# Attention with its 2048 keys in two units of 1024, products and turns alternating, and the exponential between the two high copies

## The chip, the cores and the metric

One NeuronCore of one Trainium2 chip runs the whole program. The metric is the device time of one execution in microseconds (us), less being better. A profiled execution gives a trace of every engine beside it.

## What is computed

The program is one encoder layer for two requests, a "sample" of 2048 tokens and a "prompt" of 512, with a width of 1024. A projection feeds two groups of heads: a bidirectional RWKV-7 recurrence and an attention with 8 query heads and 2 key-value heads of 64; then come an output projection and an expert-choice layer of 16 experts. The change touches the attention:

```
q = axial_rope(rms_norm(q, q_norm)); k = axial_rope(rms_norm(k, k_norm))
s = einsum(q, k) * (1 / sqrt(64))
p = softmax(s, axis=-1)
out = einsum(p, v)
```

There is no mask: each of the 2048 (512) queries sees all keys of its own request.

## The kernel before

The stages follow each other: `attention_inputs` (L91, norms, projection, rotary embedding; it leaves queries in memory and keys `KT` and values `VS` on the chip), `attention` (L416) for the sample with `n_tiles = 16` (name "sa"), `attention` for the prompt with `n_tiles = 4` ("pa"), then recurrence, routing and experts. Every engine has its own queue, a program written out by hand that runs in order; engines meet by semaphores (`wait_ge`, `then_inc`).

In `attention` a step (t, h) is a tile t of 128 queries and a head h, and `steps` (L457) runs through 8 heads of each tile. `back(t, h, n)` is the head n steps earlier, so a step of an engine works on several heads at once. The keys of a head are cut into `nb` parts of 512: 4 for the sample, 1 for the prompt. For one head:

- `score` (L607, TensorE): per part two matmuls of 128x512 into a bank `pS[k]` (high and low part of the keys, with a query that is stacked in both halves). It waits until the exponential of the same part of the last head has read the bank (L613).
- `top_of` (L565, VectorE): the maximum of each part, then of the four, then times -SCALE into `nm` (L572, L574).
- `exps` (L511, ScalarE): the exponential of a part, with its sum in `den` by an accumulator read that follows it as an instruction of its own.
- `total` (L582, VectorE): the sum of the four sums and its reciprocal; GpSimd (L505) then multiplies all 2048 probabilities by it.
- `turn` (L622, TensorE): four 128x128 transposes of a part into one of two banks `pT`; it waits until the bank's last content was read (`lo`, L627).
- `high` (L518, ScalarE) copies the turned part into `ph`, rounded, and `low` (L576, VectorE) puts the rest, `pT - ph`, into `pl`.
- `product` (L633, TensorE): values times `ph` and `pl`, for two heads at once, 256 columns; 16 matmuls a step. The first product of a pair of heads waits for all lows of both (L640).
- `evacuate` (L526, ScalarE), the fold matmul (L674, TensorE) and `finish` (L533, ScalarE) run once for a pair of heads and bring the output out; SP stores it (L473) and loads queries (L469).

Within a step of the sample the orders are, with h-2 the head two steps back:

- TensorE (L652): turn 2 of h-3, score 0, turn 3 of h-3, scores 1 and 2, turn 0 of h-2, score 3, turn 1 of h-2, the 16 products of h-4, the fold of h-6.
- ScalarE (L543): exponentials 0 and 1, high 2 and 3 of h-2, exponentials 2 and 3, high 0 and 1 of h-1, evacuate of h-5, finish of h-6.
- VectorE (L589): maxima 0 and 1, low 2 and 3 of h-3, maxima 2 and 3 and the small ones, total of h-1, low 0 and 1 of h-2.

For the prompt a step has one part of everything: on ScalarE exponential, high, evacuate of h-5 and finish of h-6.

Of the kernel before, what the change touches and what calls it, by code (L numbers as in the profile page):

```python
# [90 lines left out]
def attention_inputs(nc, x, norm1, w_in, q_norm, k_norm, rope, xT_hi, xT_lo, qT, KT, VS):  # L91
# [3 lines left out]
    with ExitStack() as ctx:  # L95
# [37 lines left out]
                 " a_sq a_hss a_hsd a_hrs a_qn a_qg a_rotA a_qc a_qr a_hi a_lo a_vhi a_vlo"  # L133
# [146 lines left out]
        def _(dve):  # L280
# [5 lines left out]
            dve.wait_ge(s["a_gain"], 16 * (1 + NH))  # L286
            dve.sem_inc(s["a_qn"], 2)
# [128 lines left out]
def attention(nc, qT, KT, VS, mixT, first_tile, n_tiles, name):  # L416
# [5 lines left out]

    nb = n_tiles // 4
    nk = n_tiles * P
    key0 = first_tile * P
    LAG = 7
    with ExitStack() as ctx:
# [4 lines left out]
        mx = sb(name + "mx", [P, 2, nb])  # L432
        top = sb(name + "top", [P, 2])
        nm = sb(name + "nm", [P, 2])
        prob = sb(name + "prob", [P, 4, nk])
        den = sb(name + "den", [P, 2, nb])
        dsum = sb(name + "dsum", [P, 2])
        rden = sb(name + "rden", [P, 2])
        ph = sb(name + "ph", [P, 2, n_tiles, 2, P], F32R)
# [3 lines left out]
        pS = [ps(f"{name}pS{k}") for k in range(nb)]  # L443
        pT = [ps(f"{name}pT{k}") for k in range(2)]
        pO = [ps(f"{name}pO{k}") for k in range(2)]
        s = sems("id q0 q1 qfree score mx nm exp ds rd norm tr hi lo pv osb fold oout st0 st1 seen", name + "_")
# [21 lines left out]
        def _(sp):  # L468
# [13 lines left out]
            with sp.Fori(0, n_tiles - 1) as t:  # L482
                for g in range(KVH):
                    sp.wait_ge(s["qfree"], KVH * t + g + 1)
                    load(t + 1, g)
                store(t)
# [4 lines left out]
        @block.gpsimd  # L491
        def _(pool):
            identity(nc, pool, identf[:], s["id"])
            pool.memset(fold[:], 0.0).then_inc(s["id"], 1)
            pool.wait_ge(s["id"], 3)
            for h in range(2):
                pool.affine_select(out=fold[:], in_=fold[:], compare_op=ALU.not_equal, fill=1.0, base=-HD * h,
                                   pattern=[[-1, HD]], channel_multiplier=1).then_inc(s["id"], 1)
                pool.wait_ge(s["id"], 4 + h)

            def step(t, h):
                if live(t):
                    pool.wait_ge(s["rd"], head(t, h) + 1)
                    pool.sem_inc(s["seen"], 1)
                    pool.tensor_scalar(prob[:, h % 4, :], prob[:, h % 4, :], rden[:, h % 2:h % 2 + 1], 1.0, ALU.mult, ALU.mult).then_inc(s["norm"], 1)  # L505

            steps(pool, step)

        @block.scalar
        def _(act):  # L510
            def exps(t, h, k):  # L511
                if live(t):
                    if k == 0:
                        act.wait_ge(s["nm"], head(t, h) + 1)
                    act.activation(prob[:, h % 4, k * 512:(k + 1) * 512], pS[k][:], ACT.Exp, bias=nm[:, h % 2:h % 2 + 1],  # L515
                                   scale=SCALE, accum_out=den[:, h % 2, k:k + 1]).then_inc(s["exp"], 1)
# [26 lines left out]
            def step(t, h):  # L543
                before = back(t, h, 1)
                exps(t, h, 0)
                if nb > 1:
                    exps(t, h, 1)
                    high(*back(t, h, 2), 2)
                    high(*back(t, h, 2), 3)
                    exps(t, h, 2)  # L550
                    exps(t, h, 3)
                    high(*before, 0)
                    high(*before, 1)
                    evacuate(*back(t, h, 5))
                    finish(*back(t, h, 6))
                else:
                    high(*before, 0)
                    evacuate(*back(t, h, 5))
                    finish(*back(t, h, 6))
# [4 lines left out]
        def _(dve):  # L564
            def top_of(t, h, k):  # L565
                if live(t):
                    dve.wait_ge(s["score"], nb * head(t, h) + k + 1)
                    ins = dve.tensor_reduce(mx[:, h % 2, k:k + 1], pS[k][:], AX.X, ALU.max)  # L568
                    if k == nb - 1:
                        ins.then_inc(s["mx"], 1)  # L570
                        dve.wait_ge(s["mx"], 2 * head(t, h) + 1)
                        dve.tensor_reduce(top[:, h % 2:h % 2 + 1], mx[:, h % 2, :], AX.X, ALU.max).then_inc(s["mx"], 1)  # L572
                        dve.wait_ge(s["mx"], 2 * head(t, h) + 2)
                        dve.tensor_scalar(nm[:, h % 2:h % 2 + 1], top[:, h % 2:h % 2 + 1], -SCALE, None, ALU.mult).then_inc(s["nm"], 1)  # L574
# [7 lines left out]
            def total(t, h):  # L582
                if live(t):
                    dve.wait_ge(s["exp"], nb * (head(t, h) + 1))
                    dve.tensor_reduce(dsum[:, h % 2:h % 2 + 1], den[:, h % 2, :], AX.X, ALU.add).then_inc(s["ds"], 1)
                    dve.wait_ge(s["ds"], head(t, h) + 1)
                    dve.reciprocal(rden[:, h % 2:h % 2 + 1], dsum[:, h % 2:h % 2 + 1]).then_inc(s["rd"], 1)  # L587

            def step(t, h):  # L589
                before = back(t, h, 2)  # L590
                top_of(t, h, 0)
                if nb > 1:
                    top_of(t, h, 1)
                    low(*back(t, h, 3), 2)
                    low(*back(t, h, 3), 3)
                    top_of(t, h, 2)
                    top_of(t, h, 3)
                total(*back(t, h, 1))
                low(*before, 0)
                if nb > 1:  # L600
                    low(*before, 1)
# [4 lines left out]
        def _(pe):  # L606
            def score(t, h, k):  # L607
                if live(t):
                    if k == 0 and h % GH == 0:
                        pe.wait_ge(s[f"q{h // GH}"], 16 * (t + 1))  # L610
                    tb, hb = back(t, h, 1)
                    if live(tb):
                        pe.wait_ge(s["exp"], nb * head(tb, hb) + k + 1)  # L613
                    for p in range(2):
                        mm = pe.matmul(pS[k][:], q[:, h // GH, h % GH, :], KT[:, 2 * (h // GH) + p, key0 + k * 512:key0 + (k + 1) * 512],  # L615
                                       start=(p == 0), stop=(p == 1))
                    mm.then_inc(s["score"], 1)
                    if k == nb - 1 and h % GH == GH - 1:
                        pe.wait_ge(s["score"], nb * (head(t, h) + 1))
                        pe.sem_inc(s["qfree"], 1)  # L620

            def turn(t, h, k):  # L622
                if live(t):
                    if k == 0:
                        pe.wait_ge(s["norm"], head(t, h) + 1)
# [26 lines left out]
            def step(t, h):  # L652
                turning, summing = back(t, h, 2), back(t, h, 4)
                if nb == 1:
                    score(t, h, 0)
                    turn(*turning, 0)
                    product(*summing, 0)
                else:
                    late = back(t, h, 3)
                    turn(*late, 2)  # L660
                    score(t, h, 0)
                    turn(*late, 3)
                    score(t, h, 1)
                    score(t, h, 2)
                    turn(*turning, 0)
                    score(t, h, 3)
                    turn(*turning, 1)
                    for k in range(nb):
                        product(*summing, k)
# [1837 lines left out]
```

## Time and profile before

| what | value |
|---|---|
| median of 3 runs | 5370.54 us |
| lowest, highest | 5363.93, 5373.64 us |
| profiled execution, its own time | 5393.33 us |
| its span in the trace | 5391.5 us |
| mean granted clock of TensorE | 0.928 of 2.4 GHz |
| busy over the span: TensorE, VectorE, ScalarE, GpSimd | 81%, 58%, 39%, 20% |
| sample attention, first to last exponential | 335.0 to 1235.1 us |
| prompt attention, first to last exponential | 1260.5 to 1354.1 us |

The busy shares are of the whole span, in which the stages have different limits; a stage is read by itself, from its own stretch of the trace. A row of a timeline is one instruction, or several of one kind in a row (x4), with the start, the duration, and in brackets the time in which the engine stood idle before it and which engine's result ended that. Instructions of one engine overlap a little, so the time that one takes from an engine is read from start to start.

### The profile page before, as it was taken

To read this page: it belongs to the slowest core of one execution; us is meant where nothing else is said; L and a number is where in the kernel's file an instruction comes from. 1 tells how busy PE (TensorE), PEld (TensorE's weight loads), DVE (VectorE), ACT (ScalarE), POOL (GpSimd) and SP (SyncE) were. 2 spreads that over 40 slices of the span, in tenths; PEclk is the share of its full clock that TensorE was granted. 3 is DMA by queue.
4 is the path that set the end of the run, shared out by engine and by line. 5 is a ranking of instruction groups with operands and counts; after the bars stand their busy time and mean duration, and the time that the engine had idled before them with its cause. 6 is when DMAs were issued, how large, how long until landed. Compare 5 with 4: busy or idle time off the path is not lost. (4 is left out here: it accounts for less than half of the span.)

```text
span 5391.5 us, 144326 instructions
## 1 busy us (share of the span) xinstructions
PE 4389.7 (81%) x61318; PEld 3987.2 (74%) x61318; DVE 3113.5 (58%) x6054; ACT 2088.0 (39%) x4040; POOL 1069.9 (20%) x829
## 2 busy tenths in 40 slices
PE   5878888886688876777777768871399999999998
PEld 5756666664687875766767766651399999999998
DVE  6867777775688883444444445556644444444443
ACT  3347777774455551111111112220143343434433
POOL 4432222222133342110001212210101011010100
PEclk9989999999899998998999889995599999999999
DMA  7810000000433322122121124430255555555553
GB/s 159 157 46 13 16 13 14 15 12 24 154 122 134 132 102 97 52 62 60 53 62 56 57 70 142 152 112 0 67 161 170 164 163 166 162 168 167 166 162 105
DMA packets 496719, 526.60 MB, mean 98 GB/s; under 512 B 74224, under 2 KB 434672, under 8 KB 496240
## 3 DMA queue, kind: packets, MB, share of 16 engines
q1 hardware_dynamic: 390256, 413.95, 24.0%
q10 hardware_dynamic: 92480, 62.93, 5.0%
q0 software_dynamic: 13504, 42.30, 3.5%
q8 instruction: 427, 7.00, 0.5%
q14 instruction: 52, 0.43, 0.0%
HBM read 372.12 MB, written 146.99 MB: 96 GB/s over the span
## 5 line engine op out<-in xcount | busy, mean ns | idle before, releaser
L2339 DVE TENSOR_TENSOR g_wlo<-g_raw,g_whi 128x2048 fp32r<-128x2048 f32 x192 | 439.1, 2287 | 129.8 <-ACT g_whi L2301 129.8
L615 PE MATMUL sapS<-KT,saq 128*128 128x512 f32 x1024 | 369.2, 443 | 122.9 <-ACT saprob L515 115.0
L2301 ACT ACTIVATE g_whi<-g_raw 128x2048 fp32r<-128x2048 f32 x192 | 366.0, 1906 | 245.4 <-DMA g_raw<-expert_w_gate 245.4
L568 DVE TENSOR_REDUCE samx<-sapS 128x1 f32<-128x512 f32 x512 | 352.8, 689 | 184.4 <-PE sapS L615 179.1
L2406 PE MATMUL g_pD<-g_whi,g_hh 128*128 128x256 f32 (+1 forms) x1536 | 437.9, 285 | 0.6
L2406 PE MATMUL g_pD<-g_whi,g_hl 128*128 128x256 f32 (+1 forms) x1536 | 429.3, 279 | 0.0
L2406 PE MATMUL g_pD<-g_wlo,g_hh 128*128 128x256 f32 (+1 forms) x1536 | 429.0, 279 | 0.0
L523 ACT ACTIVATE saph<-sapT 128x512 fp32r<-128x512 f32 x512 | 305.7, 598 | 226.4 <-PE sapT L630 219.7
L505 POOL TENSOR_SCALAR saprob<-saprob,sarden 128x2048 f32<-128x2048 f32 x128 | 254.5, 1988 | 655.4 <-DVE sarden L587 655.4
L1116 PE MATMUL c_pP<-c_xh,c_whi 128*128 128x258 f32 x1120 | 335.4, 299 | 46.5 <-DMA c_gup<-g_lora_up 27.9
L515 ACT ACTIVATE saprob<-sapS,sanm 128x512 f32<-128x512 f32 x512 | 345.9, 686 | 9.7 <-DVE sanm L574 9.6
L1474 PE MATMUL d_pP<-d_zy,d_pm 64*64 64x32 f32 x6400 | 286.6, 232 | 57.6 <-issue 57.2
L1474 PE MATMUL d_pP<-d_zy,d_br 64*64 64x32 f32 x6400 | 287.4, 228 | 54.0 <-issue 53.7
L579 DVE TENSOR_TENSOR sapl<-sapT,saph 128x512 fp32r<-128x512 f32 x512 | 326.8, 680 | 5.7 <-ACT saph L523 5.6
L1116 PE MATMUL c_pP<-c_xh,c_wlo 128*128 128x258 f32 x1120 | 324.8, 290 | 0.0
L1116 PE MATMUL c_pP<-c_xl,c_whi 128*128 128x258 f32 x1120 | 324.4, 290 | 0.0
L1417 DVE TENSOR_TENSOR d_pm<-d_pP,d_beside 128x128 f32<-128x128 f32 x400 | 114.4, 289 | 356.3 <-PE d_pP L1474 355.9
L630 PE MATMUL sapT<-saidentf,saprob 128*128 128x128 f32 x2048 | 311.7, 275 | 9.3 <-DVE sapl L579 4.5
L2399 PE MATMUL g_pG<-g_xh,g_whi 128*128 128x320 f32 x1024 | 315.9, 309 | 0.9 <-DVE g_xl L2344 0.9
L2399 PE MATMUL g_pU<-g_xh,g_whi 128*128 128x320 f32 x1024 | 315.9, 308 | 0.0
L2399 PE MATMUL g_pU<-g_xl,g_whi 128*128 128x320 f32 x1024 | 315.8, 308 | 0.0
L2399 PE MATMUL g_pG<-g_xh,g_wlo 128*128 128x320 f32 x1024 | 315.8, 308 | 0.0
(386 smaller groups left out, 13887.0 us busy)
## 6 DMA issues: line engine op xcount, KB each, us to landing
g_raw<-expert_w_gate SPq DMA_DIRECT2D x64, 1024.0 KB, 5.0
g_raw<-expert_w_up SPq DMA_DIRECT2D x64, 1024.0 KB, 5.1
g_raw<-expert_w_down SPq DMA_DIRECT2D x64, 1024.0 KB, 5.0
ops<-c_ops SPq DMA_DIRECT2D x40, 1024.0 KB, 4.0
d_bd<-ops SPq DMA_DIRECT2D x80, 512.0 KB, 4.0
c_xh<-xT_hi SPq DMA_DIRECT2D x10, 1032.0 KB, 5.6
c_xl<-xT_lo SPq DMA_DIRECT2D x10, 1032.0 KB, 8.4
x_in<-x SPq DMA_DIRECT2D x20, 512.0 KB, 7.9
```

The costliest lines, as they stand in the source:

```text
L515: act.activation(prob[:, h % 4, k * 512:(k + 1) * 512], pS[k][:], ACT.Exp, bias=nm[:, h % 2:h % 2 + 1], scale=SCALE, accum_out=den[:, h % ...
L523: act.activation(ph[:, h // 2 % 2, 4 * k:4 * k + 4, h % 2, :], pT[(nb * h + k) % 2][:].rearrange("p (c t) -> p c t", c=4), ACT.Copy).then_ ...
L568: ins = dve.tensor_reduce(mx[:, h % 2, k:k + 1], pS[k][:], AX.X, ALU.max)
L579: dve.tensor_tensor(pl[:, h // 2 % 2, 4 * k:4 * k + 4, h % 2, :], pT[(nb * h + k) % 2][:].rearrange("p (c t) -> p c t", c=4), ph[:, h // 2 ...
L615: mm = pe.matmul(pS[k][:], q[:, h // GH, h % GH, :], KT[:, 2 * (h // GH) + p, key0 + k * 512:key0 + (k + 1) * 512], start=(p == 0), stop=( ...
L630: mm = pe.transpose(pT[(nb * h + k) % 2][:, c * P:(c + 1) * P], prob[:, h % 4, m * P:(m + 1) * P], identf[:])
L1116: mm = pe.matmul(pP[g % 3][:, 0:TB + 2], w[:, c, m * P:(m + 1) * P], x[:, i % 2, c, :], start=(c == 0 and a == 0), stop=(c == DC - 1 and a ...
L1474: mm = pe.matmul(out(halves[1 - h if cross else h]), l(halves[h]), r(halves[h]), start=first, stop=last)
L2301: act.activation(w_hi[:, Q % NBUF, :, :], raw[:, Q % NRAW, :, :], ACT.Copy).then_inc(s["g_hi"], 1)
L2339: dve.tensor_tensor(w_lo[:, Q % NBUF, :, :], raw[:, Q % NRAW, :, :], w_hi[:, Q % NBUF, :, :].bitcast(F32), ALU.subtract).then_inc(s["g_lo" ...
L2399: mm = pe.matmul(out[:, 0:CAP], w[:, b, d, k * P:(k + 1) * P], x[:, e % 2, d, :], start=(d == 0 and i == 0), stop=(d == DC - 1 and i == 2))
L2406: mm = pe.matmul(pD[k][0:n, 0:WB], x[:, d, k * P:k * P + n], w[:, b, d, :], start=(d == 0 and i == 0), stop=(d == DC - 1 and i == 2))
```

## The change

Keys are taken in `NU` units of `UW` keys: two units of 1024 for the sample (`NB = 2` parts of 512 each), one of 512 for the prompt. A unit lies in two neighbouring banks; its score is four matmuls, its reduction and its exponential are one instruction each.

- The gain of the queries' norm is multiplied once by -SCALE (in `attention_inputs`), so the scores come out negated and scaled, and a minimum is the negated maximum. `top_of` is that minimum and goes into `nm` directly; the exponential has scale -1.
- Each unit's exponential uses the unit's own maximum. `common` takes the minimum of the two, `shares` the exponential of the difference; `total` weighs the two sums with the shares and gives a factor for each unit (`rate`), and GpSimd multiplies each unit by its own.
- TensorE's step: for each unit its score, then product and turn alternating, two of each; all turns are of h-2.
- ScalarE's step: for each unit high, exponential, high, with both highs of h-2; evacuate, now of h-6, after the first unit; shares and finish at the end.
- VectorE's step: for each unit the minimum, then total of h-1 (first unit) or common (second unit), then two lows of h-2.
- SP waits for the count of scores before it loads queries; TensorE's wait for its own last score of four heads and the semaphore for it are gone.

The diff, cut to its core (left out: the declarations of tiles and semaphores):

```
             dve.wait_ge(s["a_gain"], 16 * (1 + NH))
+            dve.tensor_scalar(qk_gain[:, 0:QH, :], qk_gain[:, 0:QH, :], -SCALE, None, ALU.mult).then_inc(s["a_scale"], 1)
+            dve.wait_ge(s["a_scale"], 1)
...
-    nb = n_tiles // 4
+    NU = 2 if n_tiles > 4 else 1
+    NB = n_tiles // (4 * NU)
+    nb = NU * NB
     nk = n_tiles * P
+    UW = nk // NU
     key0 = first_tile * P
...
-        pS = [ps(f"{name}pS{k}") for k in range(nb)]
+        pS = [ps(f"{name}pS{u}", (P, NB, 512)) for u in range(NU)]
...
             with sp.Fori(0, n_tiles - 1) as t:
                 for g in range(KVH):
-                    sp.wait_ge(s["qfree"], KVH * t + g + 1)
+                    sp.wait_ge(s["score"], NU * (head(t, 0) + GH * (g + 1)))
                     load(t + 1, g)
...
-                    pool.wait_ge(s["rd"], head(t, h) + 1)
+                    pool.wait_ge(s["rate"], head(t, h) + 1)
                     pool.sem_inc(s["seen"], 1)
-                    pool.tensor_scalar(prob[:, h % 4, :], prob[:, h % 4, :], rden[:, h % 2:h % 2 + 1], 1.0, ALU.mult, ALU.mult).then_inc(s["norm"], 1)
+                    for u in range(NU):
+                        keys = slice(u * UW, (u + 1) * UW)
+                        pool.tensor_scalar(prob[:, h % 4, keys], prob[:, h % 4, keys], rate[:, h % 2, u:u + 1], 1.0, ALU.mult, ALU.mult).then_inc(s["norm"], 1)
...
-            def exps(t, h, k):
+            def exps(t, h, u):
                 if live(t):
-                    if k == 0:
-                        act.wait_ge(s["nm"], head(t, h) + 1)
-                    act.activation(prob[:, h % 4, k * 512:(k + 1) * 512], pS[k][:], ACT.Exp, bias=nm[:, h % 2:h % 2 + 1],
-                                   scale=SCALE, accum_out=den[:, h % 2, k:k + 1]).then_inc(s["exp"], 1)
+                    act.wait_ge(s["nm"], NU * head(t, h) + u + 1)
+                    act.activation(prob[:, h % 4, u * UW:(u + 1) * UW], pS[u][:].rearrange("p k n -> p (k n)"), ACT.Exp, bias=nm[:, h % 2, u:u + 1],
+                                   scale=-1.0, accum_out=den[:, h % 2, u:u + 1]).then_inc(s["exp"], 1)
+
+            def shares(t, h):
+
+                if live(t):
+                    act.wait_ge(s["nmin"], head(t, h) + 1)
+                    act.activation(share[:, h % 2, :], nm[:, h % 2, :], ACT.Exp, bias=nmin[:, h % 2:h % 2 + 1], scale=-1.0).then_inc(s["share"], 1)
...
             def step(t, h):
-                before = back(t, h, 1)
-                exps(t, h, 0)
-                if nb > 1:
-                    exps(t, h, 1)
-                    high(*back(t, h, 2), 2)
-                    high(*back(t, h, 2), 3)
-                    exps(t, h, 2)
-                    exps(t, h, 3)
-                    high(*before, 0)
-                    high(*before, 1)
-                    evacuate(*back(t, h, 5))
-                    finish(*back(t, h, 6))
-                else:
-                    high(*before, 0)
-                    evacuate(*back(t, h, 5))
-                    finish(*back(t, h, 6))
+                turning = back(t, h, 2)
+                for u in range(NU):
+                    for k in range(NB):
+                        if k == NB - 1:
+                            exps(t, h, u)
+                        high(*turning, NB * u + k)
+                    if u == 0:
+                        evacuate(*back(t, h, 6))
+                if NU > 1:
+                    shares(t, h)
+                finish(*back(t, h, 6))
...
-            def top_of(t, h, k):
+            def top_of(t, h, u):
                 if live(t):
-                    dve.wait_ge(s["score"], nb * head(t, h) + k + 1)
-                    ins = dve.tensor_reduce(mx[:, h % 2, k:k + 1], pS[k][:], AX.X, ALU.max)
-                    if k == nb - 1:
-                        ins.then_inc(s["mx"], 1)
-                        dve.wait_ge(s["mx"], 2 * head(t, h) + 1)
-                        dve.tensor_reduce(top[:, h % 2:h % 2 + 1], mx[:, h % 2, :], AX.X, ALU.max).then_inc(s["mx"], 1)
-                        dve.wait_ge(s["mx"], 2 * head(t, h) + 2)
-                        dve.tensor_scalar(nm[:, h % 2:h % 2 + 1], top[:, h % 2:h % 2 + 1], -SCALE, None, ALU.mult).then_inc(s["nm"], 1)
+                    dve.wait_ge(s["score"], NU * head(t, h) + u + 1)
+                    dve.tensor_reduce(nm[:, h % 2, u:u + 1], pS[u][:].rearrange("p k n -> p (k n)"), AX.X, ALU.min).then_inc(s["nm"], 1)
+
+            def common(t, h):
+                if live(t):
+                    dve.wait_ge(s["nm"], NU * (head(t, h) + 1))
+                    dve.tensor_reduce(nmin[:, h % 2:h % 2 + 1], nm[:, h % 2, :], AX.X, ALU.min).then_inc(s["nmin"], 1)
...
             def total(t, h):
                 if live(t):
-                    dve.wait_ge(s["exp"], nb * (head(t, h) + 1))
-                    dve.tensor_reduce(dsum[:, h % 2:h % 2 + 1], den[:, h % 2, :], AX.X, ALU.add).then_inc(s["ds"], 1)
+                    dve.wait_ge(s["exp"], NU * (head(t, h) + 1))
+                    if NU == 1:
+                        dve.reciprocal(rate[:, h % 2, :], den[:, h % 2, :]).then_inc(s["rate"], 1)
+                        return
+                    dve.wait_ge(s["share"], head(t, h) + 1)
+                    dve.tensor_tensor(part[:, h % 2, :], den[:, h % 2, :], share[:, h % 2, :], ALU.mult).then_inc(s["part"], 1)
+                    dve.wait_ge(s["part"], head(t, h) + 1)
+                    dve.tensor_reduce(dsum[:, h % 2:h % 2 + 1], part[:, h % 2, :], AX.X, ALU.add).then_inc(s["ds"], 1)
                     dve.wait_ge(s["ds"], head(t, h) + 1)
                     dve.reciprocal(rden[:, h % 2:h % 2 + 1], dsum[:, h % 2:h % 2 + 1]).then_inc(s["rd"], 1)
+                    dve.wait_ge(s["rd"], head(t, h) + 1)
+                    dve.tensor_scalar(rate[:, h % 2, :], share[:, h % 2, :], rden[:, h % 2:h % 2 + 1], None, ALU.mult).then_inc(s["rate"], 1)
...
             def step(t, h):
-                before = back(t, h, 2)
-                top_of(t, h, 0)
-                if nb > 1:
-                    top_of(t, h, 1)
-                    low(*back(t, h, 3), 2)
-                    low(*back(t, h, 3), 3)
-                    top_of(t, h, 2)
-                    top_of(t, h, 3)
-                total(*back(t, h, 1))
-                low(*before, 0)
-                if nb > 1:
-                    low(*before, 1)
+                turning = back(t, h, 2)
+                for u in range(NU):
+                    top_of(t, h, u)
+                    if u == 0:
+                        total(*back(t, h, 1))
+                    elif NU > 1:
+                        common(t, h)
+                    for k in range(NB):
+                        low(*turning, NB * u + k)
...
-            def score(t, h, k):
+            def score(t, h, u):
                 if live(t):
...
                     if live(tb):
-                        pe.wait_ge(s["exp"], nb * head(tb, hb) + k + 1)
-                    for p in range(2):
-                        mm = pe.matmul(pS[k][:], q[:, h // GH, h % GH, :], KT[:, 2 * (h // GH) + p, key0 + k * 512:key0 + (k + 1) * 512],
-                                       start=(p == 0), stop=(p == 1))
+                        pe.wait_ge(s["exp"], NU * head(tb, hb) + u + 1)
+                    for k in range(NB):
+                        keys = key0 + u * UW + k * 512
+                        for p in range(2):
+                            mm = pe.matmul(pS[u][:, k, :], q[:, h // GH, h % GH, :], KT[:, 2 * (h // GH) + p, keys:keys + 512],
+                                           start=(p == 0), stop=(p == 1))
                     mm.then_inc(s["score"], 1)
-                    if k == nb - 1 and h % GH == GH - 1:
-                        pe.wait_ge(s["score"], nb * (head(t, h) + 1))
-                        pe.sem_inc(s["qfree"], 1)
...
-                    if k == 0:
-                        pe.wait_ge(s["norm"], head(t, h) + 1)
+                    if k % NB == 0:
+                        pe.wait_ge(s["norm"], NU * head(t, h) + k // NB + 1)
                     if nb * h + k >= 2 or live(t - 1):
                         pe.wait_ge(s["lo"], nb * head(t, h) + k - 1)
...
             def step(t, h):
                 turning, summing = back(t, h, 2), back(t, h, 4)
-                if nb == 1:
-                    score(t, h, 0)
-                    turn(*turning, 0)
-                    product(*summing, 0)
-                else:
-                    late = back(t, h, 3)
-                    turn(*late, 2)
-                    score(t, h, 0)
-                    turn(*late, 3)
-                    score(t, h, 1)
-                    score(t, h, 2)
-                    turn(*turning, 0)
-                    score(t, h, 3)
-                    turn(*turning, 1)
-                    for k in range(nb):
-                        product(*summing, k)
+                for u in range(NU):
+                    score(t, h, u)
+                    for k in range(NB):
+                        product(*summing, NB * u + k)
+                        turn(*turning, NB * u + k)
```

## Rows read from the trace of the kernel before

**Rows 1.** Stages (sample, prompt): length, busy us by engine, granted clock, DMA
```profile
900.00:1200.00 300.00, 260.73 (x1734) 208.84 (x1734) 236.94 (x506) 225.29 (x549) 84.17 (x43) 1.00 0.05 13
1300.00:1330.00 30.00, 20.46 (x114) 14.00 (x113) 19.11 (x65) 15.55 (x41) 6.91 (x10) 1.00 0.13 37
```

**Rows 2.** Sample attention, tile saprob: duration min/median/max, first and last start
```profile
L505 POOL TENSOR_SCALAR saprob<-saprob,sarden x128: 1973/1987/2000, 341.2 to 1236.5; 128x2048 f32<-128x2048 f32 x128
```

**Rows 3.** Prompt attention, tile of probabilities: GpSimd's row
```profile
L505 POOL TENSOR_SCALAR paprob<-paprob,parden x32: 691/691/693, 1264.1 to 1355.5; 128x512 f32<-128x512 f32 x32
```

**Rows 4.** Waits, 600 to 1200 us: for whom, total us, times, longest
```profile
PE sapS L615 <- ACT saprob L515: 74.6, 84, 0.9
```

**Rows 5.** Timeline of TensorE, 800 to 815 us: start, duration, instruction, idle before it
```profile
807.49 0.60 PE L630 MATMUL sapT<-saidentf,saprob 128*128 128x128 f32 x4
807.85 0.71 PE L615 MATMUL sapS<-KT,saq 128*128 128x512 f32 x2
808.40 0.60 PE L630 MATMUL sapT<-saidentf,saprob 128*128 128x128 f32 x4
...
810.35 0.73 PE L615 MATMUL sapS<-KT,saq 128*128 128x512 f32 x2 [0.89 <-ACT saprob L515]
...
812.18 0.36 PE L647 MATMUL sapO<-saph,VS 128*128 128x256 f32 x1
...
814.24 0.65 PE L674 MATMUL sapO<-sao_sb,safold 128*64 128x256 f32 x2
```

**Rows 6.** Timeline of ScalarE, 800 to 815 us
```profile
809.03 0.60 ACT L523 ACTIVATE saph<-sapT 128x512 fp32r<-128x512 f32 x1 [0.31 <-PE sapT L630]
809.53 0.68 ACT L515 ACTIVATE saprob<-sapS,sanm 128x512 f32<-128x512 f32 x1
810.10 0.20 ACT L515 ACTIVATION_READ_ACCUMULATOR saprob<-sapS,sanm 128x1 f32 x1
810.19 0.69 ACT L515 ACTIVATE saprob<-sapS,sanm 128x512 f32<-128x512 f32 x1
```

**Rows 7.** Timeline of VectorE, 800 to 815 us
```profile
803.16 1.28 DVE L579 TENSOR_TENSOR sapl<-sapT,saph 128x512 fp32r<-128x512 f32 x2
804.36 1.41 DVE L568 TENSOR_REDUCE samx<-sapS 128x1 f32<-128x512 f32 x2
...
808.60 0.69 DVE L568 TENSOR_REDUCE samx<-sapS 128x1 f32<-128x512 f32 x1 [1.00 <-PE sapS L615]
```

**Rows 8.** VectorE by line and shape: busy us, mean ns, idle before
```profile
L2339 DVE TENSOR_TENSOR g_wlo<-g_raw,g_whi 128x2048 fp32r<-128x2048 f32 x192 | 439.1, 2287 | 129.8 <-ACT g_whi L2301 129.8
L568 DVE TENSOR_REDUCE samx<-sapS 128x1 f32<-128x512 f32 x512 | 352.8, 689 | 184.4 <-PE sapS L615 179.1
```

**Rows 9.** Timeline of the sample attention's first step
```profile
334.61 0.16 DVE L572 TENSOR_REDUCE satop<-samx 128x1 f32<-128x4 f32 x1
334.80 0.15 DVE L574 TENSOR_SCALAR sanm<-satop 128x1 f32<-128x1 f32 x1
334.99 0.69 ACT L515 ACTIVATE saprob<-sapS,sanm 128x512 f32<-128x512 f32 x1 [6.59 <-DVE sanm L574]
```

**Rows 10.** Groups of ScalarE by line and shape
```profile
L2301 ACT ACTIVATE g_whi<-g_raw 128x2048 fp32r<-128x2048 f32 x192 | 366.0, 1906 | 245.4 <-DMA g_raw<-expert_w_gate 245.4
```

**Rows 11.** Timeline of the prompt attention, 1290 to 1300 us
```profile
1291.54 0.38 ACT L531 ACTIVATE pao_sb<-papO 128x256 f32<-128x256 f32 x1
...
1291.97 0.65 PE L674 MATMUL papO<-pao_sb,pafold 128*64 128x256 f32 x2 [0.56 <-ACT pao_sb L531]
...
1292.64 0.73 PE L615 MATMUL papS<-KT,paq 128*128 128x512 f32 x2
1293.41 0.69 DVE L568 TENSOR_REDUCE pamx<-papS 128x1 f32<-128x512 f32 x1 [0.94 <-PE papS L615]
...
1294.33 0.60 ACT L523 ACTIVATE paph<-papT 128x512 fp32r<-128x512 f32 x1 [1.75 <-PE papT L630]
...
1294.96 0.69 DVE L579 TENSOR_TENSOR papl<-papT,paph 128x512 fp32r<-128x512 f32 x1 [0.23 <-ACT paph L523]
```

More of the change, by code:

```diff
@@ L132, in attention_inputs @@
         s = sems("a_id a_const a_gain a_wl0 a_wl1 a_wl2 a_wl3 a_whi a_wlo0 a_wlo1 a_x0 a_x1 a_cs0 a_cs1 a_ss a_sd a_rs a_xn a_tr a_xh a_xl a_proj a_q"
-                 " a_sq a_hss a_hsd a_hrs a_qn a_qg a_rotA a_qc a_qr a_hi a_lo a_vhi a_vlo"
+                 " a_sq a_hss a_hsd a_hrs a_qn a_qg a_rotA a_qc a_qr a_hi a_lo a_vhi a_vlo a_scale"
                  " a_rtr a_qo a_qs0 a_qs1 a_ko a_st0 a_st1 a_zero a_xfree a_csfree")
@@ L431, in attention @@
         q = sb(name + "q", [P, 2, GH, P], F32R)
-        mx = sb(name + "mx", [P, 2, nb])
-        top = sb(name + "top", [P, 2])
-        nm = sb(name + "nm", [P, 2])
+        nm = sb(name + "nm", [P, 2, NU])
+        nmin = sb(name + "nmin", [P, 2])
+        share = sb(name + "share", [P, 2, NU])
+        part = sb(name + "part", [P, 2, NU])
         prob = sb(name + "prob", [P, 4, nk])
-        den = sb(name + "den", [P, 2, nb])
+        den = sb(name + "den", [P, 2, NU])
         dsum = sb(name + "dsum", [P, 2])
         rden = sb(name + "rden", [P, 2])
+        rate = sb(name + "rate", [P, 2, NU])
         ph = sb(name + "ph", [P, 2, n_tiles, 2, P], F32R)
@@ L442, in attention @@
         o_out = sb(name + "o_out", [HD, 2, 2 * P])
-        pS = [ps(f"{name}pS{k}") for k in range(nb)]
+        pS = [ps(f"{name}pS{u}", (P, NB, 512)) for u in range(NU)]
         pT = [ps(f"{name}pT{k}") for k in range(2)]
         pO = [ps(f"{name}pO{k}") for k in range(2)]
-        s = sems("id q0 q1 qfree score mx nm exp ds rd norm tr hi lo pv osb fold oout st0 st1 seen", name + "_")
+        s = sems("id q0 q1 score nm nmin exp share part ds rd rate norm tr hi lo pv osb fold oout st0 st1 seen", name + "_")
         block = ctx.enter_context(nc.Block())
@@ L606, in _ @@
         def _(pe):
-            def score(t, h, k):
+            def score(t, h, u):
                 if live(t):
-                    if k == 0 and h % GH == 0:
+                    if u == 0 and h % GH == 0:
                         pe.wait_ge(s[f"q{h // GH}"], 16 * (t + 1))
```

## The prediction

> **What bounds the kernel now.** The change lies in the two attention stages, so I read the stages first, then one step closely. In the stage table the sample attention (2048 keys) shows TensorE busy 87%, VectorE 79%, ScalarE 75% of the stretch, at granted clock 1.00 [rows 1]: no engine is full. GpSimd normalises one head per step, and its 128 instructions start from 341.2 to 1236.5 us, so a step takes 895.3 / 127 = 7.05 us [rows 2]. The prompt attention (512 keys) gives 91.4 / 31 = 2.95 us [rows 3].
>
> The list of waits over 600 us (85 steps) has TensorE waiting 74.6 us in 84 waits for an exponential, 0.89 us each [rows 4]. In TensorE's order of work that wait stands ahead of the third score [rows 5]: score 2 of a head needs the bank that the last head's exponential 2 reads, and ScalarE has that exponential behind a high copy of turned probabilities, which had to wait for turn 3. The reader is to see at 809.03 to 810.30 us on ScalarE: copy, exponential, accumulator read [rows 6], and 0.05 us later, at 810.35, score 2 on TensorE. Around the wait TensorE is packed: a turn 0.36 us (807.49 to 807.85), a score of two matmuls 0.55 us (807.85 to 808.40), 16 products 2.06 us (812.18 to 814.24) [rows 5]. VectorE idles 1.00 us a step, ahead of the first maximum [rows 7]. So now TensorE's own order sets the step, with one wait in it; VectorE and ScalarE have slack.
>
> **The change, part by part.** The new step needs its own bound. I look for a ring of waits that goes through the queues in their new order.
>
> VectorE's queue per unit u is: minimum of 1024, small ones, low 2u, low 2u+1. ScalarE's is: high 2u, exponential u, high 2u+1. High 2u+1 stands behind the exponential, the exponential waits for the minimum, low 2u+1 waits for high 2u+1, and the next minimum is queued behind low 2u+1. This ring closes on itself, with no buffer in it that could give slack, and is gone through twice a step. Before, maxima of two parts stood together and the lows behind them belonged to copies issued earlier, so nothing like it was there.
>
> Its price, term by term:
> - Minimum of 1024. No row shows it. A reduction of 512 takes 0.689 us; a VectorE pass goes from 0.689 at 512 to 2.287 at 2048, 1.04 ns an element [rows 8]. So 0.689 + 512 x 1.04 ns = 1.22 us. Below: 1024 x 1.04 ns alone, 1.07, if the fixed part went; above: 1.38, two whole ones of today. I take 1.22, since nothing but the width differs.
> - VectorE to ScalarE: 334.80 + 0.15 to 334.99, 0.04 us [rows 9].
> - Exponential of 1024. The 512 one holds ScalarE 0.57 us until its accumulator read starts, and the next instruction starts 0.09 later (809.53, 810.10, 810.19) [rows 6]. A copy of 2048 takes 1.906 against 0.60 at 512, 0.85 ns an element [rows 6, 10], so 512 more cost 0.44: 0.57 + 0.44 + 0.09 = 1.10 us to the next start. Bounds: not less; more by 0.13 if a copy, other than an exponential, waits until the 0.20 us read has ended.
> - High copy 0.60, ScalarE to VectorE 0.03 (1294.33 + 0.60 to 1294.96) [rows 11], and from the low's start to the next VectorE start 0.60 (two lows from 803.16, the next maximum at 804.36) [rows 7].
>
> Sum: 1.22 + 0.04 + 1.10 + 0.60 + 0.03 + 0.60 = 3.59 us a unit, 7.18 a step.
>
> What lies beside this ring is covered: total's four dependent small instructions (about 0.19 each, the spacing of 334.61 and 334.80 [rows 9], 0.76 us) and low 2u (0.60) fit in the 1.74 us between the minimum's end and the start of low 2u+1; common (0.2) likewise. The share's small exponential stands behind the last high copy, where ScalarE is free for the next minimum's 1.22 us. GpSimd does two passes instead of one, under two extra waits; nothing queued there is due until the next step. If that cover went, total would add up to 0.8 us a step. On SP the query load waits for the score count itself; it is one load for four heads, with four steps to land in, so nothing. TensorE no longer waits for its own scores before signalling a free query buffer; that is inside the 7.05, and the new sum doesn't contain it. The evacuation of an output goes one step later; the fold after it has the rest of the step. Scaling the query gain by -1/8 costs one small VectorE instruction in the first stage, under 1 us, beside weight loads; it replaces the small scaling of every head.
>
> Second, the products move from the step's end to right behind score 0. The first product of a pair of heads waits for all lows of both heads, and the last of them, low 3 of the step before, is the last thing VectorE did. Behind that wait TensorE has turn 0, and ScalarE's high 0 waits for turn 0, ahead of exponential 0. This meets every second step. Count from the minimum's start: low 3 began 0.60 earlier and ends at 0.08; product 0 starts at 0.13 (0.05 across, as above); four products at 2.06 / 16 each take 0.51; turn 0 starts at 0.64, ends 0.60 later [rows 5]; high 0 at 1.27, and the exponential 0.50 behind it (809.03 to 809.53 [rows 6]) at 1.77. It could have begun at 1.26. So 0.51 us more in every second step. Bounds: nothing, if lows run ahead; 0.65 if the first of the products takes longer after a stop. I take 0.51, worked out of the rows.
>
> Mean step: 7.18 + 0.26 = 7.44 us; 128 x (7.44 - 7.05) = +50 us.
>
> TensorE's work is no bound: per unit a score of four matmuls at most 1.10, eight products 1.03, two turns 0.72; twice that and half a fold (0.67, 1291.97 to 1292.64 [rows 11]) is 6.03 us. Nor does its larger idle share speak for a lower clock: the prompt attention has it busy 68% at granted clock 1.00 [rows 1].
>
> Prompt attention: one unit, with high and exponential in the order exponential, high. The ring is 0.69 + 0.04 + 0.66 + 0.60 + 0.03 + 0.60 = 2.62 us. But the evacuation comes in the same step as its fold, behind high. In every second step the next score waits for it on TensorE's queue: from high, 0.50 to the evacuation, 0.38 of it, 0.05, fold 0.67, then 0.77 from score to reduction (1292.64 to 1293.41) [rows 11], 2.37 where the ring takes 1.23: 3.76. Mean 3.19 against 2.95 [rows 3]: 32 x 0.24 = +8 us; bounds, nothing and the evacuation's whole delay in every step, +26. Filling and draining of the stages: nothing, 5 us either way.
>
> Sum: +58 us. The profiled execution took 5393.3 us, 22.8 over the median of the runs shown (5370.5) and 19.7 over their highest. It would be 5451 after; against the median 5428.5, and I forecast 5428.
>
> **The rivals.**
> (a) TensorE still sets the step, and the 0.89 us wait simply goes. For it: it is the busiest engine, and VectorE (four fixed parts saved) and ScalarE both get less work. The place is TensorE's order, the price 6.03 against 7.05: 128 x -1.02 = -131 us, with the prompt +8: 5248. It decides only if a unit's ring takes under 3.0 us, and the change is faster at all only under 3.5. Against it: the ring's rows add up to 3.59. The Trainium skill (Perfetto Trace Analysis, Identifying the Most-Contended Engine) says to judge by occupancy and to relieve the engine with the most. By that rule this change, which takes work off the second and third busiest, would be a gain of some kind; the trace does not agree that occupancy limits here, since none reaches 90% [rows 1].
> (b) The ring alone, without the 0.51: lows run ahead of the products. 7.18: +17 and +8, 5395. For it: only half of the steps have the wait. Against: VectorE does low 3 last, whatever the rest does.
> (c) The copy waits for the accumulator read: 0.13 more a unit, 7.70 a step, +83 and +8: 5461. For it: no row shows a copy behind an exponential without another wait. Against: an exponential does not wait so.
>
> **How the numbers follow.** Forecast (ring and product wait) 0.62, (c) 0.18, (b) 0.09, (a) or something between it and no change 0.11. About 0.2% (11 us) is what a measurement of this kernel can tell from no change. Faster: 0.09, most of (a). Same: 0.06, the rest of (a) and (b) with a minimum near 1.07, which takes up to 38 us off. Slower: 0.85. The range reaches from (b) less 15 of those 38, 5380, to (c) with the upper first product (0.14 in 64 steps, 9 us) and 5 us of filling, 5475; (a) lies outside.
>
> **What would show it.** Right: a step of 7.3 to 7.6 us on GpSimd; no wait of a score for an exponential; the minimum 1.22 us and never idle before it; VectorE idle before the second low of each unit, released by ScalarE's high copy; ScalarE idle before the exponential, released by the minimum, in odd steps, and before high 0, released by a turn, in even steps; TensorE waiting before the first product of a pair for a low. Wrong: a step of 6.0 to 6.5 with TensorE without gaps, or a minimum well under 1.2 us.

## The result and the profile after

The changed kernel takes 5447.1 us (median of 4 runs, 5440.1 to 5451.6) against 5369.8 for the kernel before: a ratio of 1.0144, 95% interval 1.0126 to 1.0161, so 77 us slower. The profiled execution took 5451.6 us, 4.5 over its median, where the one of before lay 23.6 over its own; so the spans differ by 58 us only (5449.9 against 5391.5), and 58.4 + 23.6 - 4.5 = 77.5 is the difference of the medians again.

The tile of probabilities of the sample gives the mean step; GpSimd now makes two passes for a head, so the last start is of a second pass, about 1.1 us behind the first of that head:

```profile
L513 POOL TENSOR_SCALAR saprob<-saprob,sarate x256: 1109/1120/1142, 335.9 to 1303.0; 128x1024 f32<-128x1024 f32 x128
```

(1303.0 - 335.9 - 1.1) / 127 = 7.61 us a step, against 7.05 [rows 2]: 127 x 0.56 = +71 us. (The expectations below speak of 7.65: that is counted from the third step on, by the starts of exponentials.) The prompt's row is:

```profile
L513 POOL TENSOR_SCALAR paprob<-paprob,parate x32: 691/692/692, 1331.3 to 1427.2; 128x512 f32<-128x512 f32 x32
```

95.9 / 31 = 3.09 against 2.95 [rows 3], +4.5 us. The two come to 75.6 us, 2 short of the 77. That the spans differ by less has its place behind the attention, in stages that the change leaves alone: from the last normalisation of the prompt to the end they took 4036.0 us in the profiled execution of before (1355.5 to 5391.5) and 4022.7 in that of after (1427.2 to 5449.9).

VectorE's timeline shows the ring. The columns are as in [rows 7]:

```profile
803.48 1.22 DVE L576 TENSOR_REDUCE sanm<-sapS 128x1 f32<-128x1024 f32 x1
...
805.32 0.68 DVE L586 TENSOR_TENSOR sapl<-sapT,saph 128x512 fp32r<-128x512 f32 x1
806.45 0.69 DVE L586 TENSOR_TENSOR sapl<-sapT,saph 128x512 fp32r<-128x512 f32 x1 [0.45 <-ACT saph L536]
807.06 1.22 DVE L576 TENSOR_REDUCE sanm<-sapS 128x1 f32<-128x1024 f32 x1
...
810.04 0.69 DVE L586 TENSOR_TENSOR sapl<-sapT,saph 128x512 fp32r<-128x512 f32 x1 [0.93 <-ACT saph L536]
810.65 1.21 DVE L576 TENSOR_REDUCE sanm<-sapS 128x1 f32<-128x1024 f32 x1
...
814.40 0.69 DVE L586 TENSOR_TENSOR sapl<-sapT,saph 128x512 fp32r<-128x512 f32 x1 [1.00 <-ACT saph L536]
815.48 1.23 DVE L576 TENSOR_REDUCE sanm<-sapS 128x1 f32<-128x1024 f32 x1 [0.39 <-PE sapS L629]
```

From minimum to minimum: 803.48, 807.06, 810.65, so 3.58 and 3.59 us, and then 815.48, 4.83 later. The minimum never waits in the first three, and the second low of each unit waits for a high copy (0.45 and 0.93 us). ScalarE in the same stretch:

```profile
804.73 1.12 ACT L522 ACTIVATE saprob<-sapS,sanm 128x1024 f32<-128x1024 f32 x1 [0.79 <-DVE sanm L576]
805.74 0.19 ACT L522 ACTIVATION_READ_ACCUMULATOR saprob<-sapS,sanm 128x1 f32 x1
805.83 0.59 ACT L536 ACTIVATE saph<-sapT 128x512 fp32r<-128x512 f32 x1
...
808.31 1.12 ACT L522 ACTIVATE saprob<-sapS,sanm 128x1024 f32<-128x1024 f32 x1 [0.96 <-DVE sanm L576]
809.32 0.19 ACT L522 ACTIVATION_READ_ACCUMULATOR saprob<-sapS,sanm 128x1 f32 x1
809.42 0.59 ACT L536 ACTIVATE saph<-sapT 128x512 fp32r<-128x512 f32 x1
...
812.07 0.60 ACT L536 ACTIVATE saph<-sapT 128x512 fp32r<-128x512 f32 x1 [1.88 <-PE sapT L641]
812.57 1.11 ACT L522 ACTIVATE saprob<-sapS,sanm 128x1024 f32<-128x1024 f32 x1
```

The exponential waits for the minimum (0.79, 0.96 us), and the copy starts 0.09 us behind the start of the accumulator read: the ring. At 812.07 it is the other way round: high 0 waited 1.88 us for a turn, and the exponential came only behind it, though its minimum had been done at 810.65 + 1.21 = 811.86. TensorE says why:

```profile
807.80 1.19 PE L629 MATMUL sapS<-KT,saq 128*128 128x512 f32 x4
810.86 0.38 PE L658 MATMUL sapO<-saph,VS 128*128 128x256 f32 x1 [1.88 <-DVE sapl L586]
811.08 0.28 PE L658 MATMUL sapO<-sapl,VS 128*128 128x256 f32 x1
811.20 0.28 PE L658 MATMUL sapO<-saph,VS 128*128 128x256 f32 x1
...
811.44 0.60 PE L641 MATMUL sapT<-saidentf,saprob 128*128 128x128 f32 x4
811.79 0.45 PE L658 MATMUL sapO<-saph,VS 128*128 128x256 f32 x1
812.03 0.42 PE L658 MATMUL sapO<-sapl,VS 128*128 128x256 f32 x1
812.25 0.41 PE L658 MATMUL sapO<-saph,VS 128*128 128x256 f32 x1
...
812.68 1.05 PE L641 MATMUL sapT<-saidentf,saprob 128*128 128x128 f32 x4
813.38 2.06 PE L629 MATMUL sapS<-KT,saq 128*128 128x512 f32 x4
```

The first product of a pair stood 1.88 us for a low (810.04 + 0.69 = 810.73), with turn 0 at 811.44 behind it. And from 811.79 on products start 0.22 us apart instead of 0.12 (811.08 to 811.20), and the score of four takes 2.06 us instead of 1.19: the granted clock, 1.00 before, is 0.50 from 812 to 815 us, 1.2 instead of 2.4 GHz, after the stop. Not every stop does this: the trace of the sample has 59 of 1.8 to 2.1 us ahead of a pair's first product, and the clock fell 28 times. The stage table of the later sample attention says the same, with the clock third from the end:

```profile
900.00:1200.00 300.00, 256.74 (x1599) 218.81 (x1598) 223.61 (x432) 193.85 (x391) 86.61 (x78) 0.94 0.04 13
```

0.94 where it had been 1.00 [rows 1]. The list of waits over the same 600 us as in [rows 4]:

```profile
ACT saph L536 <- PE sapT L641: 145.9, 137, 2.5
DVE sapl L586 <- ACT saph L536: 135.1, 174, 1.0
PE sapO L658 <- DVE sapl L586: 76.6, 39, 2.0
...
ACT saprob L522 <- DVE sanm L576: 64.1, 79, 1.0
```

TensorE's wait for an exponential is gone from it, and in its place stand the four waits of the ring and of the pair's first product. (ScalarE's wait for a turn was there before, 144.7 us, but in 297 waits of 0.8 us at most instead of 137 of up to 2.5.)

### The profile page after: what moved, and what is told of

It reads as the page before. It is cut to its first block and busy times, and to the rows that moved or that the text cites. A ratio compares the mean times of both kernels' runs of the same rounds, so it can differ in the third digit from the quotient of the medians.

```text
span 5449.9 us, 144050 instructions
## 1 busy us (share of the span) xinstructions
PE 4436.7 (81%) x61317; PEld 4068.1 (75%) x61318; DVE 3117.4 (57%) x5831; ACT 2042.3 (37%) x3656; POOL 1099.0 (20%) x957
## 5 line engine op out<-in xcount | busy, mean ns | idle before, releaser
L586 DVE TENSOR_TENSOR sapl<-sapT,saph 128x512 fp32r<-128x512 f32 x512 | 353.7, 691 | 228.3 <-ACT saph L536 223.3
L513 POOL TENSOR_SCALAR saprob<-saprob,sarate 128x1024 f32<-128x1024 f32 x256 | 284.1, 1122 | 693.6 <-DVE sarate L602 693.6
L658 PE MATMUL sapO<-saph,VS 128*128 128x256 f32 x1024 | 305.3, 319 | 126.3 <-DVE sapl L586 126.3
L641 PE MATMUL sapT<-saidentf,saprob 128*128 128x128 f32 x2048 | 336.2, 290 | 17.6 <-DVE sapl L586 17.1
L629 PE MATMUL sapS<-KT,saq 128*128 128x512 f32 x1024 | 320.5, 437 | 10.6 <-DMA saq<-qT 8.0
L522 ACT ACTIVATE saprob<-sapS,sanm 128x1024 f32<-128x1024 f32 x256 | 285.0, 1113 | 112.7 <-DVE sanm L576 112.4
L658 PEld LDWEIGHTS sapO<-saph,VS 128*128 128x128 f32 x1024 | 203.2, 198 | 163.5 <-DVE sapl L586 119.1
L576 DVE TENSOR_REDUCE sanm<-sapS 128x1 f32<-128x1024 f32 x256 | 311.3, 1216 | 14.9 <-PE sapS L629 14.3
```

The source lines that it names most:

```text
L576: dve.tensor_reduce(nm[:, h % 2, u:u + 1], pS[u][:].rearrange("p k n -> p (k n)"), AX.X, ALU.min).then_inc(s["nm"], 1)
L586: dve.tensor_tensor(pl[:, h // 2 % 2, 4 * k:4 * k + 4, h % 2, :], pT[(nb * h + k) % 2][:].rearrange("p (c t) -> p c t", c=4), ph[:, h // 2 ...
L629: mm = pe.matmul(pS[u][:, k, :], q[:, h // GH, h % GH, :], KT[:, 2 * (h // GH) + p, keys:keys + 512], start=(p == 0), stop=(p == 1))
L641: mm = pe.transpose(pT[(nb * h + k) % 2][:, c * P:(c + 1) * P], prob[:, h % 4, m * P:(m + 1) * P], identf[:])
L658: mm = pe.matmul(pO[p][:, 0:2 * P], VS[:, first_tile + m, h // GH, :], r[:, p, m, :, :].rearrange("p h t -> p (h t)"), start=(m == 0 and i ...
```

## The experiments

Six kernels, each an edit of the changed one. The kernel before ran beside them: 5389.8 us for the first four and 5385.0 for the last two, so all are compared by their ratio to it. Mean steps of the sample are worked out from the row of GpSimd, as above.

| kernel | ratio to before (95%) | step, us | granted clock, 900 to 1050 us |
|---|---|---|---|
| changed kernel | 1.0144 (1.0126 to 1.0161) | 7.61 | 0.94 |
| turn before product | 1.0014 (1.0004 to 1.0024) | 7.13 | 1.00 |
| exponential last | 0.9817 (0.9801 to 0.9834) | 6.24 | 1.00 |
| score twice | 1.0103 (1.0085 to 1.0120) | 7.44 | 1.00 |
| exponential first | 1.0359 (1.0342 to 1.0377) | 8.48 | 0.95 |
| both edits, prompt's evacuation | 0.9716 (0.9697 to 0.9735) | 5.96 | 1.00 |
| minimum first | 1.0343 (1.0323 to 1.0362) | 8.51 | 1.00 |

### Turn before product

```
-                        product(*summing, NB * u + k)
                         turn(*turning, NB * u + k)
+                        product(*summing, NB * u + k)
```

> TensorE's step takes turn before product in each part, nothing else moves. Theory A (the ring of minimum, exponential, second high copy and low, 3.58 us a unit, plus the wait of the first product of a pair in every second step, which stands ahead of turn 0): turn 0 no longer stands behind that wait, so the extra in every second step goes, and the mean step of the sample falls from 7.65 to 7.16 to 7.25 us, 51 to 62 us of the whole: 5385 to 5396 us, still over the kernel before. If the clock still falls in TensorE's stop and makes turn 1 late: 7.35, about 5409. Rival B (alternating products and turns costs TensorE time in itself): the number of changes between them is the same, so 5440 to 5455.

Measured: 5397.7 us, ratio 1.0014. The step, and the stage table with the clock at 1.00:

```profile
L513 POOL TENSOR_SCALAR saprob<-saprob,sarate x256: 1114/1123/1142, 336.4 to 1243.0; 128x1024 f32<-128x1024 f32 x128
```

```profile
900.00:1050.00 150.00, 135.66 (x861) 106.84 (x859) 118.38 (x231) 104.40 (x211) 46.21 (x43) 1.00 0.04 12
```

(1243.0 - 336.4 - 1.1) / 127 = 7.13 us: the bare ring, twice 3.58, in every step but the first few, which have no turns yet. Expected was 0.3 to 0.5% over the kernel before; it is 0.14% (0.04 to 0.24), hardly to be told from no change. The wait of the first product, and what the clock took behind it, were 1.30% of the time, some 70 us of the 77. Rival B falls: the alternation itself stayed.

### Exponential last

```
                     for k in range(NB):
-                        if k == NB - 1:
+                        if NU == 1:
                             exps(t, h, u)
                         high(*turning, NB * u + k)
+                    if NU > 1:
+                        exps(t, h, u)
```

> For the sample the exponential of a unit goes behind both high copies; units, products and turns stay. Theory A: the low no longer waits for an exponential, the ring is open, and TensorE sets the step: 12.0 us of work for two steps plus a stop of 0.7 at the pair's first product, 6.35 a step: 127 x -1.30 = -165 us, 5282, some 1.6% under the kernel before. Rival B (the alternation costs TensorE) or rival C (the long units themselves are what costs): a step of 7.0 or more, 5365 us or more.

Measured: 5290.6 us, ratio 0.9817.

```profile
L513 POOL TENSOR_SCALAR saprob<-saprob,sarate x256: 1117/1125/1144, 336.6 to 1130.5; 128x1024 f32<-128x1024 f32 x128
```

```profile
900.00:1050.00 150.00, 144.00 (x982) 124.64 (x980) 136.16 (x265) 118.94 (x240) 52.81 (x49) 1.00 0.05 16
```

6.24 us a step, near the 6.35 expected, and TensorE is busy 96% of the stretch. Units, products and turns are those of the changed kernel: so neither the long units nor the alternation made it slow, but the place of the exponential ahead of a high copy. With the ring open the change is a gain of 1.8%.

### Score twice

```
-                    for k in range(NB):
+                    for k in list(range(NB)) * (2 if NU > 1 and u == 0 and h % 2 == 0 else 1):
                         keys = key0 + u * UW + k * 512
```

> In every second step, the one in which the first product of a pair waits, the score of unit 0 is computed twice into the same banks: 64 x 4 matmuls, some 56 us more for TensorE, put where it stands idle. If the fall of the granted clock after that stop is what lengthens half of these steps beyond 7.8 us (theory D): the stop shrinks from 1.9 to about 1.0 us, the granted clock of the sample attention goes from 0.94 to 0.98 or more, and the time falls by 10 to 25 us to 5422 to 5437 although there is more work. If the clock has no part in it: 5445 to 5465.

Measured: 5446.4 us, ratio 1.0103 against 1.0144 of the changed kernel: 0.41%, 22 us faster, with 256 matmuls of 512 columns more. (At the 5369.8 us of the kernel before in the first comparison the ratio gives 5425, in the range expected if the clock has a part.)

```profile
L513 POOL TENSOR_SCALAR saprob<-saprob,sarate x256: 1112/1124/1142, 336.6 to 1282.1; 128x1024 f32<-128x1024 f32 x128
```

```profile
900.00:1050.00 150.00, 135.59 (x864) 112.82 (x863) 114.36 (x222) 99.58 (x201) 44.50 (x40) 1.00 0.05 15
```

The clock stays at 1.00 and the step is 7.44 us. By the starts of the exponentials, every step in which the pair's product waits now takes 7.8 us and every other 7.2, which is what the undisturbed steps of the changed kernel take; there 20 of 62 of the one kind and 30 of 63 of the other took longer, up to 8.6. So the wait alone is worth 0.6 us in every second step, and the fall of the clock about 0.17 us on the mean step.

### Exponential first

```
+                    exps(t, h, u)
                     for k in range(NB):
-                        if k == NB - 1:
-                            exps(t, h, u)
                         high(*turning, NB * u + k)
```

> The exponential of a unit goes ahead of both high copies. Theory A: a second copy (0.50 us to the next start) comes into the ring, 4.08 a unit and 8.17 a step; the wait of the first product no longer delays an exponential, so that is all: 127 x 0.52 = +66 us, 5513. Rival B or C (the order of exponential and copies does not matter): 5440 to 5455.

Measured: 5581.0 us, ratio 1.0359, so 2.1% over the changed kernel, about 116 us where 66 were expected. The sign held and the ring grew, but by another member than expected, and the size did not hold. VectorE:

```profile
806.66 1.29 DVE L585 TENSOR_TENSOR sapl<-sapT,saph 128x512 fp32r<-128x512 f32 x2 [1.57 <-ACT saph L536]
807.87 1.21 DVE L575 TENSOR_REDUCE sanm<-sapS 128x1 f32<-128x1024 f32 x1
809.00 0.15 DVE L595 TENSOR_TENSOR sapart<-saden,sashare 128x2 f32<-128x2 f32 x1
...
810.84 1.29 DVE L585 TENSOR_TENSOR sapl<-sapT,saph 128x512 fp32r<-128x512 f32 x2 [1.04 <-ACT saph L536]
812.04 1.22 DVE L575 TENSOR_REDUCE sanm<-sapS 128x1 f32<-128x1024 f32 x1
```

The first low now waits for the first copy, which stands behind the exponential, and the second low follows it at once (806.66, 1.29 us for two); the minimum comes 4.17 us after the last one. Not a copy (0.50) came into the ring but a low (0.60): 3.58 + 0.60. And the first product still stops TensorE and the clock falls again, which my expectation had left out:

```profile
900.00:1050.00 150.00, 116.72 (x722) 98.09 (x722) 98.95 (x195) 85.25 (x178) 38.73 (x35) 0.95 0.04 12
```

### Both edits, and the prompt's evacuation one step earlier

Turn before product and exponential last, as above, and:

```
-                        evacuate(*back(t, h, 6))
+                        evacuate(*back(t, h, 6 if NU > 1 else 5))
```

> For the sample both edits together: turn before product on TensorE, and the exponential behind both high copies; for the prompt the evacuation goes back to one step earlier (h-5, as in the kernel before). Theory A: TensorE's remaining stop at the pair's first product (about 0.5 us in every second step) is covered by turn 0, and the sample's step falls from 6.26 to 6.0 to 6.1, its own work of 6.03; 127 x -0.2 = -25 us. The prompt's step falls from 3.12 to the ring of 2.62 to 2.75, 31 x -0.4 = -13 us. Together some 38 us under the run with the exponential last: a ratio of 0.973 to 0.976 to the kernel before. Rival (the prompt's step is held by something else than evacuation and fold): prompt 3.0 to 3.1 and a ratio of 0.977.

Measured: 5232.5 us, ratio 0.9716: faster than both kernels, 2.8% under the one before.

```profile
L513 POOL TENSOR_SCALAR saprob<-saprob,sarate x256: 1112/1121/1136, 336.8 to 1094.7; 128x1024 f32<-128x1024 f32 x128
```

```profile
900.00:1050.00 150.00, 150.00 (x1027) 127.88 (x1027) 138.22 (x276) 125.32 (x253) 55.57 (x50) 1.00 0.06 16
```

```profile
L513 POOL TENSOR_SCALAR paprob<-paprob,parate x32: 691/691/692, 1119.3 to 1200.8; 128x512 f32<-128x512 f32 x32
```

(1094.7 - 336.8 - 1.1) / 127 = 5.96 us a step, and TensorE is busy 150.00 of 150 us: here its own work sets the step, 6.03 by the sum of the prediction. The prompt's step is (1200.8 - 1119.3) / 31 = 2.63 us against 3.09, the ring of 2.62 that the prediction worked out. The ratio came out a little under the 0.973 to 0.976 expected. The three parts were measured together; the prompt's is told apart by its own stage.

### Minimum first

Turn before product as in the first experiment, the exponential between the copies, and on VectorE:

```
                     top_of(t, h, u)
+                    if NU > 1:
+                        low(*(turning if u else back(t, h, 3)), 1 if u else 3)
                     if u == 0:
                         total(*back(t, h, 1))
                     elif NU > 1:
                         common(t, h)
-                    for k in range(NB):
-                        low(*turning, NB * u + k)
+                    low(*turning, NB * u)
```

> With turn before product as in the first run, and the exponential still between the copies, VectorE takes the next unit's minimum ahead of the last unit's second low. That opens the ring of minimum, exponential, copy, low. Theory A, worked on: it closes another one, through TensorE: low (0.68 + 0.05), turn (0.36), product (0.51), score until the minimum starts (1.19), minimum (1.13 to the next start): 3.92 a unit, 7.84 a step, and 0.6 for the fold in every second step: 7.84 to 8.15, against 7.165 without the edit: +85 to +125 us, a ratio of 1.017 to 1.025 to the kernel before. Rival (only a ring that holds the long exponential counts): the step falls to 6.2 to 6.6 and the ratio to 0.98.

Measured: 5569.8 us, ratio 1.0343. The ring of the exponential is open, yet the kernel is 3.3% slower than the one that keeps it. The second ring is plain on TensorE and VectorE:

```profile
809.10 0.66 PE L642 MATMUL sapT<-saidentf,saprob 128*128 128x128 f32 x4 [1.01 <-DVE sapl L586]
809.51 0.36 PE L659 MATMUL sapO<-saph,VS 128*128 128x256 f32 x1
...
810.07 1.09 PE L630 MATMUL sapS<-KT,saq 128*128 128x512 f32 x4
```

```profile
807.22 1.23 DVE L576 TENSOR_REDUCE sanm<-sapS 128x1 f32<-128x1024 f32 x1 [2.25 <-PE sapS L630]
808.36 0.68 DVE L586 TENSOR_TENSOR sapl<-sapT,saph 128x512 fp32r<-128x512 f32 x1
...
811.20 1.22 DVE L576 TENSOR_REDUCE sanm<-sapS 128x1 f32<-128x1024 f32 x1 [0.85 <-PE sapS L630]
812.34 0.68 DVE L586 TENSOR_TENSOR sapl<-sapT,saph 128x512 fp32r<-128x512 f32 x1
```

The low of 808.36 lets the turn at 809.10 go, behind that come product and the score of 810.07, the minimum of 811.20 waits 0.85 us for it, and the next low stands behind that: 3.98 us a unit, 3.92 expected. The step is (1419.4 - 336.9 - 1.1) / 127 = 8.51 us, over the 8.15 expected at most: I had left out that the pair's first product, waiting for that late low, lies in this ring in every second step: by the starts of the minimum that unit takes 4.5 us, and the one with the fold 4.7. TensorE's stops are at most 1.6 us long here, and the clock stays up:

```profile
900.00:1050.00 150.00, 110.42 (x714) 90.57 (x712) 95.57 (x190) 92.54 (x175) 37.91 (x34) 1.00 0.04 11
```

## Why the prediction was right

It forecast 5428 us, 58 over the kernel before, in a range to 5475, and 77 were measured: the sign and the ring held, two sizes and one denial did not.

- **The ring**, 3.59 us a unit: measured 3.58 to 3.59 in the undisturbed units of the changed kernel and alone in "turn before product". Its terms held: a minimum of 1.216 us against 1.22, an exponential of 1.113 us with 1.10 to the next start (804.73 to 805.83), a copy directly behind it. With that falls rival (c), in which the copy waits until the accumulator read has ended. (By its own rows (c) would cost 0.20 - 0.09 = 0.11 us a unit, not 0.13, and the gap into which low 2u fits is 1.77, not 1.74; neither touches the sum.) Moving the exponential out of the ring took 3.3% off, adding a low to it put 2.1% on, the clock's part included.
- **The first product's wait**, forecast 0.51 us in every second step: 0.6, by "score twice". The low's end to the product is 0.13 us (810.73 to 810.86), not 0.05, and the first product after a stop takes 0.22 of the four's 0.58.
- **The clock**: "Nor does its larger idle share speak for a lower clock" is the step that failed. The sum put nothing for it, and it cost 22 us by "score twice". The busy share of the prompt stage was the wrong thing to look at: I had the stop ahead of the pair's first product in the sum, and did not ask what one long stop does, other than many short ones. The row cited is of 1300 to 1330 us; earlier in the trace of before, ahead of the same stage, TensorE stood 6.25 us for its queries, and there the clock is 0.50:

```profile
1258.20 1.19 PE L615 MATMUL papS<-KT,paq 128*128 128x512 f32 x2 [6.25 <-DMA paq<-qT]
1260.00:1270.00 10.00, 5.16 (x13) 3.05 (x14) 4.29 (x16) 2.82 (x7) 1.38 (x2) 0.50 0.00 0
```

- **The prompt**, forecast +8: +4.5, by the wait on the evacuation that was named; undone, its step is 2.63.
- Rival (a), TensorE setting the step at 6.03, was not this kernel but is the one with both edits. Rival (b), the ring alone, is "turn before product".

The pieces of the measured 77: ring 127 x (7.13 - 7.05) = 10, wait 127 x (7.44 - 7.13) = 39, clock 127 x (7.61 - 7.44) = 22, prompt 4.5; that is 76. The forecast had 17, 33, 0 and 8: the ring and the prompt came out smaller and the wait larger, and that the three together came within 4 us of their 58 is luck in part. What the forecast lacks is the clock. By its fall two of the signs named were missed too: the step was 7.61 us where 7.3 to 7.6 was named, and the minimum waited for a slowed score at times (0.39 us at 815.48, 8 times in 600 us).

The Trainium skill (Perfetto Trace Analysis, Optimization Strategy) says to find the semaphore that an engine waits for in its gaps, and to make what it depends on start sooner or complete faster. The runs agree as far as the order goes: without any instruction taken away, moving two lines in two queues brought the step from 7.61 to 5.96.

## What to carry to other kernels

When work is rearranged over queues that run in order, write down each queue's order and look for a ring: a wait, then what is queued behind it, then who waits for that, until it comes back. Its length, from durations in the trace of before, bounds the step whatever the engines' busy shares are; each new order must be searched again, since opening one ring can close another. And where one engine is left standing in a single long stop, ask what that does to its clock.

## What the runs showed of the hardware

TensorE's granted clock in the sample attention did not follow its busy share. It was 0.94 with TensorE busy 86% (256.74 of 300 us) in the changed kernel, and 1.00 with 74% in "minimum first". In the changed kernel the longest stops were 2.0 us, ahead of the pair's first product; with the score twice they were shorter, 1.1 us, and the clock stayed up. The other kernels fit: stops of up to 2.4 us and a clock of 0.95 in "exponential first", up to 1.6 us and 1.00 in "minimum first" (stops of 600 to 1200 us in all four). Why only 28 of the 59 stops of the changed kernel brought the clock down stays open. The Trainium skill (TensorE: Matmul & The Clock Gate, What's actually happening) says that the clock has two levels, gated down by default and released by activity; the trace agrees on the two, with products 0.12 and 0.22 us apart.
